# FFN down projection: eight of 22 k-tiles as one group of seven block products

**Profile.** How to read it: one execution, slowest core, us unless ns; L and a number is a source line. 1 busy time by engine, 2 the same in 40 slices (tenths; PEclk the granted TensorE clock), 3 DMA queues, 4 the chain that set the end, 5 groups by cost and what they waited for, 6 DMA issues and landing times.

```text
span 2535.4 us, 31609 instructions
## 1 busy us (share of the span) xinstructions
PE 2515.2 (99%) x11659; PEld 2101.4 (83%) x11659; DVE 1871.1 (74%) x2269; ACT 1171.9 (46%) x1614; POOL 233.7 (9%) x260
## 2 busy tenths in 40 slices
PE   8999999999999999999999999999999999999998
PEld 7888888888888888888888888888888888888887
DVE  8988358889883599853666998539985469899843
ACT  6445226664452444532225545335544237654531
POOL 0000004800000000000000000000000047200000
PEclk9999999999999999999999999999999999999999
DMA  6765332156753367543333675444755321357542
GB/s 213 167 165 134 93 87 79 34 150 157 179 112 104 122 163 171 124 113 103 96 96 117 160 167 126 116 138 124 172 130 130 100 82 43 116 148 170 132 119 79
DMA packets 508087, 318.66 MB, mean 126 GB/s; under 512 B 287392, under 2 KB 435616, under 8 KB 507936
## 3 DMA queue, kind: packets, MB, share of 16 engines
q1 hardware_dynamic: 499296, 285.19, 40.8%
q0 software_dynamic: 8640, 31.46, 7.3%
HBM read 248.68 MB, written 2.10 MB: 99 GB/s over the span
## 4 chain that ended last, share of the span: by engine, by line
PE 92%; DVE 4%; ACT 2%; issue 1%; POOL 1%; SPq 0%; DMA 0%; DVEq 0%; ACTq 0%
PE pair L580 30%; PE pair L582 30%; PE pair L581 30%; PE pair L815 1%; DVE wl L1657 1%; ACT wh L1184 0%; PE pair L891 0%; PE pair L890 0%; ACT Qf L1215 0%; PE pair L629 0%; DVE Xl L1669 0%; DMA raw<-in_ffn_w_up 0%; DVE X L1669 0%; DVE part L1644 0%; DVE a_mx L1893 0%
## 5 line engine op out<-in xcount | busy, mean ns | idle before, releaser
L1657 DVE TENSOR_TENSOR wl<-raw,wh 128x1024 fp32r<-128x1024 f32 (+2 forms) x547 | 645.5, 1184 | 410.0 <-ACT wh L1184 408.3
L1184 ACT ACTIVATE wh<-raw 128x1024 fp32r<-128x1024 f32 (+2 forms) x547 | 561.3, 1030 | 748.5 <-PE pair L582 706.9
L580 PE MATMUL pair<-Hh,wl 128*128 128x512 f32 (+1 forms) x1061 | 408.7, 385 | 0.0
L582 PE MATMUL pair<-Hh,wh 128*128 128x512 f32 (+1 forms) x1061 | 408.3, 385 | 0.0
L581 PE MATMUL pair<-Hl,wh 128*128 128x512 f32 (+1 forms) x1061 | 408.3, 385 | 0.0
L580 PE MATMUL pair<-wh,Xl 128*128 128x512 f32 (+2 forms) x976 | 374.7, 384 | 7.5 <-ACT Xh L1215 7.4
L580 PE MATMUL pair<-wh,Sl 128*128 128x512 f32 x960 | 373.7, 389 | 0.4 <-DVE wl L1657 0.3
L582 PE MATMUL pair<-wh,Xh 128*128 128x512 f32 (+2 forms) x976 | 373.6, 383 | 0.0
L581 PE MATMUL pair<-wl,Xh 128*128 128x512 f32 (+2 forms) x976 | 373.6, 383 | 0.0
L582 PE MATMUL pair<-wh,Sh 128*128 128x512 f32 x960 | 373.5, 389 | 0.0
L581 PE MATMUL pair<-wl,Sh 128*128 128x512 f32 x960 | 373.5, 389 | 0.0
(11 more groups left out here) (330 smaller groups left out, 3278.3 us busy)
## 6 DMA issues: line engine op xcount, KB each, us to landing
raw<-in_ffn_w_gate SPq DMA_DIRECT2D x120, 512.0 KB, 5.1
raw<-in_ffn_w_up SPq DMA_DIRECT2D x120, 512.0 KB, 4.4
raw<-in_ffn_w_down SPq DMA_DIRECT2D x114, 512.0 KB, 3.8
part<-raw POOLq DMA_DIRECT2D x54, 512.0 KB, 5.2
H<-H SPq DMA_DIRECT2D x288, 64.0 KB, 3.8
H<-squares SPq DMA_DIRECT2D x192, 64.0 KB, 2.1
raw<-in_c_w_in SPq DMA_DIRECT2D x24, 512.0 KB, 3.8
raw<-in_w_in SPq DMA_DIRECT2D x10, 512.0 KB, 3.8
```

The source lines that it names most:

```text
L580: e.matmul(o, ll, rh, start=start, stop=False, skip_group_check=again)
L582: i = e.matmul(o, lh, rh, start=False, stop=stop, skip_group_check=again)
L1184: e.activation(part_of(n, wh), source_of(n), ACT.Copy).then_inc(whi.up(("w", n)), 1)
L1657: e.tensor_tensor(part_of(n, wl), source_of(n), part_of(n, wh).bitcast(F), ALU.subtract).then_inc(wlo.up(("w", n)), 1)
```

**Timings so far.**

| | before |
|---|---|
| time, median of 3 runs | 2537.31 us (2537.11 to 2538.99) |
| profiled execution, its own time | 2537.24 us |
| its span | 2535.4 us |
| TensorE (PE) busy | 2515.2 us, 99%, 11659 matmuls |
| weight loads (PEld) busy | 2101.4 us, 83% |
| VectorE (DVE) busy | 1871.1 us, 74% |
| ScalarE (ACT) busy | 1171.9 us, 46% |
| GpSimd (POOL) busy | 233.7 us, 9% |
| granted TensorE clock, mean | 0.999 |
| chain that ended last, by engine | PE 92%, DVE 4%, ACT 2% |

**Task.**

```python
def swiglu(x, w_gate, w_up, w_down):
    return (jax.nn.silu(x @ w_gate) * (x @ w_up)) @ w_down

...
        x = x + 0.5 * swiglu(rms_norm(x, ffn1_norm[layer]),
                             ffn1_w_gate[layer], ffn1_w_up[layer], ffn1_w_down[layer])
...
def swiglu_2(h, w_gate, w_up, w_down):
    return (jax.nn.silu(h @ w_gate) * (h @ w_up)) @ w_down
```

**Patch.** K-tiles 12 to 19 leave the passes over output tiles, which keep 14 k-tiles (0 to 11, 20 and 21). The product of those eight k-tiles (1024 hidden features) with all 1024 output features is made as one group of seven block products of the Strassen-Winograd form, each of 512 x 512 weights with 256 tokens. It runs after the passes for output tiles 0 to 3 and before those for 4 to 7. As in the passes, weights are stationary and tokens moving: each block product has 16 pairs of 128 x 128 weights and 256 tokens, three matmuls for each. Sums of weight blocks are made as in the gate and up groups (by VectorE, and t4 by an adding DMA of GpSimd); differences of the hidden tensor (Df, Dh, Dl) go where Xh and Xl lie, which are free then, so Xh and Xl of the next stage are written after the group ("dused"). The results are combined and added onto X by VectorE. The passes' order of k-tiles, and the last output tile's hooks, follow.

```diff
@@ -25,8 +25,9 @@
 DOWN = ((0, 2, 4), (2, 4, 4), (4, 6, 4), (6, 7, 8), (7, 8, 8))
 
 
-FIRST_PASS = (*range(16), 20, 21, *range(16, 20))
-CONVERTED = (6, *(min(p + 7, 18) for p in range(15)), *range(19, 23), 22, 22, 22)
+BLOCKED = 12
+PLAIN_KS = (*range(BLOCKED), 20, 21)
+CONVERTED = (6, *(min(p + 7, 14) for p in range(14)))
 
 
 FIRST = ((0, 128), (128, 256), (256, 512), (512, 768), (768, 1024))
@@ -153,9 +154,16 @@
                 k = k0 + 256 * kh
                 blocks[name, kh] = ([(0, (0, 512), 0, rows_of(w, k, k + 256, n0, n0 + 512))], 512, 2)
         got.append((s, n0 == 0, blocks))
-    down = chunks_down(wd, wg.shape[1])
-    down[4], down[5] = down[5], down[4]
-    return got + down
+    for t0, t1, per in DOWN:
+        if t0 == 4:
+            blocks = {}
+            for kh in range(2):
+                for name, k0, n0 in (("B11", 0, 0), ("B12", 0, 512), ("B21", 512, 0), ("B22", 512, 512)):
+                    k = 128 * BLOCKED + k0 + 256 * kh
+                    blocks[name, kh] = ([(0, (0, 512), 0, rows_of(wd, k, k + 256, n0, n0 + 512))], 512, 2)
+            got.append((s, None, blocks))
+        got += chunks(wd, 0, 128 * BLOCKED, 128 * t0, 128 * t1, per) + chunks(wd, GROUPED, wd.shape[0], 128 * t0, 128 * t1)
+    return got
 
 
 LOADS = (("B11", 0), ("B12", 0), ("B11", 1), ("B12", 1), ("B22", 0), ("B22", 1), ("B21", 0), ("B21", 1))
@@ -206,7 +214,7 @@
         for name in UNITS:
             for kh in range(2):
                 b11, b12, b21, b22 = (("raw", raw[b, kh]) for b in ("B11", "B12", "B21", "B22"))
-                part = ("part", kh)
+                part = ("part", kh + (2 if first is None else 0))
                 source, total = {
                     "t1": (b12, (b11, b12, None) if first and s in ADDED_FIRST else (b12, b11, ALU.add)), "t2": (part, (b22, b12, ALU.add)),
                     "t3": (b11, (part, b11, ALU.subtract)), "t4": (part, (b21, part, ALU.add if first and kh else None)),
@@ -217,7 +225,7 @@
                     behind[len(units) - 1] = len(units)
                 elif total:
                     sums.setdefault(len(units) - (1 if first else 2), []).append(len(units))
-                unit(512, 2, range(N_RING), 3, source, total)
+                unit(512, 2, *((PLAIN, 2) if first is None else (range(N_RING), 3)), source, total)
     return loads, units, release, sums, behind, adds, group_loads
 
 
@@ -285,7 +293,9 @@
         turned_in = [Event(sem(f"turned_in{m}")) for m in range(6)]
 
         X = sb("X", [128, KT, T], F)
+        Xh_at = -(-(place[0] - 128) // 256) * 256 + 128
         Xh = sb("Xh", [128, KT, T], R)
+        Xl_at = -(-(place[0] - 128) // 256) * 256 + 128
         Xl = sb("Xl", [128, KT, T], R)
         raw = [sb(f"raw{i}", [128, CAP], F) for i in PLAIN]
         wh = [sb(f"wh{i}", [128, CAP], R) for i in PLAIN]
@@ -339,7 +349,11 @@
         Sh = [at(f"Sh{j}", [128, 4, 256], R, 45056 + 8192 * j) for j in range(4)]
         Sl = [at(f"Sl{j}", [128, 4, 256], R, 49152 + 8192 * j) for j in range(4)]
         part = [at(f"part{j}", [128, CAP], F, 77824 + 4096 * j) for j in range(2)]
+        part += [at("part2", [128, CAP], F, 90112), nc.alloc_sbuf_tensor_at("part3", [128, CAP], F, offset=acc_at)]
         totals = part
+        Dh = [nc.alloc_sbuf_tensor_at(f"Dh{j}", [128, 4, 256], R, offset=Xh_at + 4096 * j) for j in range(4)]
+        Df = [nc.alloc_sbuf_tensor_at(f"Df{j}", [128, 4, 256], F, offset=Xl_at + 4096 * j) for j in range(4)]
+        Dl = [nc.alloc_sbuf_tensor_at(f"Dl{j}", [128, 4, 256], R, offset=Xl_at + 4096 * j) for j in range(4)]
         wh.append(at("wh3", [128, CAP], R, 86016))
         wl.append(at("wl3", [128, CAP], R, 90112))
         raw += [at(f"raw{i}", [128, CAP], F, 94208 + 4096 * (i - 3)) for i in range(3, N_RAW)]
@@ -682,23 +696,23 @@
...
                     bank = take(LAST[part][0], name)
-                    for k in range(22):
-                        if k == len(rows):
...
-                        if part == 1 and k == 5:
+                        if part == 1 and i == 3:
                             early_sums(0)
-                        if part == 1 and k == 6:
+                        if part == 1 and i == 4:
                             sums(0)
-                        if part == 1 and k == 14:
+                        if part == 1 and i == 11:
                             factors(0)
-                        if part == 1 and k == 18:
+                        if part == 1 and i == 12:
                             early_sums(1)
                 sums(1)
                 factors(1)
@@ -753,6 +767,52 @@
+            def blocked(s):
+
+                a, b, d, x = pairs_of(s)
+
+                def inputs(k0, q0):
+                    def parts(k):
+                        w.wait_ge(act, ("hh", s, k0 + k))
+                        w.wait_ge(dve, ("hl", s, k0 + k))
+                        return Hh(k0 + k)[:, q0:q0 + 256], Hl[:, k0 + k, q0:q0 + 256]
+                    return parts
+
+                def sums(j):
+                    def parts(k):
+                        w.wait_ge(act, ("Dh", s, j))
+                        w.wait_ge(dve, ("Dl", s, j))
+                        return Dh[j][:, k, :], Dl[j][:, k, :]
+                    return parts
+
+                def turned_product(p, name, parts, start=True):
+                    into = take_pair(p, (name, s))
+                    for kh in range(2):
+                        u, h, l, _ = chunk()
+                        for kk in range(2):
+                            rh, rl = parts(2 * kh + kk)
+                            for f in range(4):
+                                fresh = start and f % 2 == 0 and kh == 0 and kk == 0
+                                names = [("used", u)] if kk and f == 3 else []
+                                if kh and kk and f == 3:
+                                    names.append((name, s))
+                                sl, q = slice(128 * f, 128 * f + 128), slice(256 * (f % 2), 256 * (f % 2) + 256)
+                                o, again = into[:, f // 2, q], not fresh
+                                e.matmul(o, l[:, kk, sl], rh, start=fresh, stop=True, skip_group_check=again)
+                                e.matmul(o, h[:, kk, sl], rl, start=False, stop=True, skip_group_check=True)
+                                i = e.matmul(o, h[:, kk, sl], rh, start=False, stop=True, skip_group_check=True)
+                                if names:
+                                    i.then_inc(mm.up(*names), 1)
+
+                turned_product(a, "dA", inputs(BLOCKED, 0))
+                turned_product(x, "dE", sums(2))
+                turned_product(b, "dB", sums(1))
+                turned_product(d, "dD", sums(0))
+                turned_product(b, "dB2", inputs(BLOCKED + 4, 256))
+                turned_product(a, "dA2", inputs(BLOCKED + 4, 0), False)
+                turned_product(x, "dE2", sums(3), False)
+                mm.also(("dused", s))
+
             def ffn(s):
                 rest(s)
 
@@ -778,12 +838,14 @@
                 half = last_block(s) < 128
 
                 for t0, t1, _ in DOWN if s < 9 else DOWN[0:-1]:
+                    if t0 == 4:
+                        blocked(s)
                     into = [take(down_bank(s, t), ("down", s, t)) for t in range(t0, t1)]
-                    order = list(FIRST_PASS if t0 == 0 else range(22))
+                    order = list(PLAIN_KS)
                     while order:
                         u, h, l, nk = chunk()
                         for kk in range(nk):
-                            first = len(order) == 22
+                            first = len(order) == len(PLAIN_KS)
                             k = order.pop(0)
                             last = not order
                             w.wait_ge(act, ("hh", s, k))
@@ -1242,6 +1304,12 @@
                         w.wait_ge(dve, ("x", s, t))
                         x_square(s, t)
 
+            def output(s, t, gain):
+                if gain:
+                    x_high(s, t, gain, "dused", s)
+                w.wait_ge(dve, ("x", s, t))
+                x_square(s, t)
+
             def hidden_high(s, k):
                 rows = last_block(s) if k == 21 else 128
                 w.wait_ge(mm, (("D", "B", "E", "E2", "E2", "E2")[k // 4], s, 4))
@@ -1314,17 +1382,41 @@
                         if u == 10:
                             silu_late(s, g)
                         if u in (10, 11, 12) and g == 4:
-                            for k in FIRST_PASS[2 * u - 20:2 * u - 18]:
+                            for k in PLAIN_KS[2 * u - 20:2 * u - 18]:
                                 hidden_high(s, k)
                 if s == 1:
                     constants()
-                for p in range(22):
-                    if p in (0, 4, 8, 12, 16, 18):
+                for p in range(14):
+                    if p in (0, 4, 8, 12):
                         use()
```

(126 more changed lines are left out.)

**After the run.** Change in run time: +0.86%.

The changed kernel takes 2560.18 us (median of 4, 2558.76 to 2560.34) against 2537.36 us for the kernel before: 1.0086 times as long, 95% interval 1.0074 to 1.0098. It is 22.8 us slower, where 2521 us were forecast. The profiled execution has a span of 2558.6 us (2535.4 before).

What follows compares the result with a forecast made beforehand. TensorE was taken to bound the kernel, busy for 99% of the span, down projections included. 2537.3 us less 18.9 us of matmul time plus 2.8 us of waits and tail gave about 2521 us, range 2515 to 2532.

Steps and rivals of the forecast that it cites:

- What a product costs on TensorE: Down projections, per FFN: 192 512-wide matmuls (43.5 us) go, 336 256-wide (40.3 us) come; net -3.1 us, -19 us in six.
- The two units converted ahead cover that: Blocked group's busiest four units: VectorE's 11 operations need 13.4 us in 11.5 us; two units converted ahead absorb the excess.
- 0.3 us of waits per FFN: Blocked group in each FFN: guessed TensorE waits of 0.3 us, part of the 2.8 us added to the forecast.
- VectorE's tight place: Busiest four units of the blocked group: four conversions and six or seven other operations, 13.4 us in 11.5 us.
- strongest way to the slower side: VectorE waits for last turned hidden tiles before differences, starving conversions: 5 us lost per FFN, about 2548 us; slower 0.07.
- The tail: Shortened last output tile, at the kernel's end: guessed loss of 1 us, part of the 2.8 us added.

**Why the prediction was wrong.**

The changed kernel is slower because VectorE, which works in program order, had the low part of the second weight unit of each blocked group (the seven block products) ready 3.8 us after TensorE needed it, in all six FFNs: 22.9 us of waits, and 30.7 us at half clock with them. With VectorE's order changed and nothing else the same work took 2523.9 us and not 2560.2.

**What a product costs on TensorE: right.** The prediction replaced 192 matmuls with 512 tokens, 0.2264 us apart, by 336 with 256 tokens, 0.120 us apart, for each FFN: 43.5 us by 40.3 us. The run with VectorE's order changed, which has neither the waits nor the half clock, shows 0.120 us inside the group, and its down projections take 698.9 us in sum against 715.8 before, 16.9 us less where 18.9 were foretold. The missing 2 us lie at the entry into the group, which the sum didn't have: there the first two distances of starts are longer by 0.28 us in four FFNs and by 0.73 us in the last two, where TensorE waits 0.5 us for ScalarE's copy of a k-tile, 2.6 us in all; the last FFN, which had 256-token matmuls before, saves some 0.3 us more than the others. The two distances also give the fixed part: 106.4 ns for 256 more tokens leave 13.6 ns for each matmul beside its columns. The Trainium skill, TensorE: Matmul & The Clock Gate, section "Wait — 56ns, not 53.3ns?", has N / 2.4 GHz plus about 2.5 ns for back-to-back matmuls, by which 256 columns would take an estimated 109.2 ns; this trace doesn't agree, as the matmuls here, each with a weight load of its own, start 120.0 ns apart.

**"The two units converted ahead cover that", and so 0.3 us of waits per FFN: the step that failed.** The waits were 3.8 us per FFN. The prediction looked for VectorE's tight place among the last units of the group, where the results are combined and added onto X (four conversions and seven other operations in 11.5 us). There no wait came. The tight place is the start of the group. From the moment the last turned k-tiles are there (246.0 us in the first FFN) VectorE must form four differences and their low parts, make the low parts of eight k-tiles, add weight blocks and convert units, in the order of its program, and the second blocked unit stood behind all of it: its low part was ready at 269.4 us, 23.4 us after the pause, and TensorE had needed it at 265.5. This happened in all six FFNs, 22.9 us of waits. I had counted VectorE's work for the busiest four units and not from its last forced pause to its first deadline.

**The main cause, shown.** With nothing changed but the order on VectorE (the low parts of two differences and of k-tiles 16 to 19 and the additions of output tiles 2 and 3 moved behind the first blocked units) the kernel took 2523.9 us against 2560.2 us; waits and slow clock were gone. So the 22.8 us of loss are 36.3 us that VectorE's order costs less a saving of 13.5 us (2537.4 less 2523.9). The range of the prediction, 2515 to 2532 us, held for that kernel and not for this one.

**How VectorE came to be late.** Its queue was long and it started late, and mending either was enough to make the kernel faster than the one before. It had paused for the last turned tiles (2.8 us) and for ScalarE's copy of k-tile 12 (1.15 us), which stands in ScalarE's order behind a conversion that waits for a buffer of TensorE. Without the first pause alone (the differences formed from k-tiles that lay ready, which gives other results with the same work) the time was 2560.3 us in a single run, as the second pause grew to 4.0 us; without the second alone (ScalarE's copies of k-tiles 12 to 19 moved ahead of its two conversions) 2550.9 us; without both 2530.4 us, with all of VectorE's work in the old order. The prediction's strongest way to the slower side was the first of these pauses, with 5 us per FFN and 2548 us. The direction was that one, and that pause was one of the two; but taking it away alone won nothing, the queue behind it and the second pause were missing from the account, and the price of 30 us in six FFNs stands against 36.3 measured.

**The clock: a term that the sum didn't have.** In the changed kernel the granted clock was 0.50 for 3.4 or 6.8 us around or just behind the end of each of the six waits, 30.7 us in all, and matmuls with 256 tokens then started 0.213 us apart. With TensorE kept at work through the wait by matmuls that nothing uses, the clock stayed at full up to the tail and the kernel took 2554.7 us: with the slow stretches 5.5 us went, and the other 30.8 us of the 36.3 are the waiting. That run had 2.2 us more of waits at the first unit of the group, which nothing explains, so the slow stretches may have cost up to an estimated 7.7 us. The Trainium skill, TensorE: Matmul & The Clock Gate, section "Terms", puts the penalty at the throttled time times (1 - K/N), an estimate of 15 us for 30.7 us at half; the runs here don't agree, with 5.5 us measured, a third of it, or half by the higher estimate. 2.3 us of the slow time fell into waits, and part of the rest was time that TensorE would else have spent waiting for the third unit, 0.6 us per FFN in the run with the idle matmuls.

**The tail: right in kind, small.** I had put 1 us on the shortened last output tile. There TensorE's wait for ScalarE's squares of the second half of the tokens grew from 1.0 to 2.4 us, as VectorE first spent 2.4 us (from 2545.3 us) on the results of the first half and only then added the second half onto X (2547.8 us), and the end of the kernel lies 2.0 us further from the last matmul of the projection. No run isolates the rest of these 2.0 us, nor the 1.2 us between the down projections of the last two FFNs.

**What to carry to other kernels.**

Where a change gives a helper engine more work, don't compare sums by stage: take its last pause that another engine or a transfer forces on it, list in program order what it must do from there to its next deadline, and look at what stands in the queue ahead of the deadline without being due. Here moving 4.9 us of such work, and 1.4 us of additions that stood ahead of the third unit, turned a loss of 22.8 us into a gain of 13.7. Two pauses in a row can hide each other, so mending one may show nothing. And each wait of TensorE of 3.8 us brought a stretch of half clock with it, so such a wait costs more than itself.

**What the runs showed that I had not expected.**

The half clock doesn't coincide with the wait that goes with it. In the first FFN it came 1.4 us after TensorE had begun to work again (work from 269.50 us, 0.50 from 270.91 us); over the six FFNs it began between 0.8 us before that moment and 1.5 us after it, so it is looked for both inside a wait and behind it. All waits of 3.8 us had it. With ScalarE's copies moved ahead the waits were 2.1 to 3.3 us, and five of the six had it, the one of 2.1 us too, but not one of 3.2. Waits of 0.6 us never had it. What it costs depends on who is behind: while TensorE runs at half clock VectorE catches up, and 30.7 us at half clock cost 5.5 us, at most an estimated 7.7. The profile's releaser of the wait, ScalarE's wh, was not the one that TensorE waited for: that high part had been there since 261.0 us, and VectorE's low part ended last.
